# Up weights of the experts issued from ScalarE's queue

## What was changed

The up load moves out of SyncE's loop. ScalarE issues it, for tile j+4, behind its SiLU of the third token tile of tile j+1. The first three tiles of the first pass are still loaded whole by SyncE, and gate and down weights are as they were.

```diff
+        def load_half(eng, i, e, j):
+
+            src = a[("w_moe_gate", "w_moe_up")[i]][0, bass.ds(e, 1), :, STARTS[j]:STARTS[j] + WIDTHS[j]].rearrange(
+                "a (p c) n -> (a p) c n", c=KC)
+            eng.dma_start(gate_up_view(j)[:, i], src).then_inc(sem(f"g{j % RING}_loaded"), 16)
...
                 j %= NJ
-                view = gate_up_view(j)
-                for i, wt in enumerate(("w_moe_gate", "w_moe_up")):
-                    src = a[wt][0, bass.ds(e, 1), :, STARTS[j]:STARTS[j] + WIDTHS[j]].rearrange("a (p c) n -> (a p) c n", c=KC)
-                    sp.dma_start(view[:, i], src).then_inc(sem(f"g{j % RING}_loaded"), 16)
+                load_half(sp, 0, e, j)
+                if first:
+                    load_half(sp, 1, e, j)
...
+            def load_up(e, j, final):
+
+                if j < NJ or not final:
+                    load_half(act, 1, e + j // NJ, j % NJ)
...
                         if not alone:
                             chunks(act, "h_b", n, j)
                             silu(1, n, j + 1)
+                            load_up(n % NE, j + 1 + RING, final)
...
                 tokens(NE * k)
+                if k == 1:
+                    for b in range(TB):
+                        act.wait_ge(sem(f"y1{b}_gathered"), 16)
+                if k > 0:
+                    for j in range(RING):
+                        load_half(act, 1, 0, j)
                 for part in range(2):
                     silu(part, NE * k, 0)
+                load_up(0, RING, False)
```

## The program it belongs to

```python
def swiglu(h, w_gate, w_up, w_down):
    return (jax.nn.silu(h @ w_gate) * (h @ w_up)) @ w_down

def moe_swiglu(h, w_router, w_gate, w_up, w_down):
    ...
    y = jnp.zeros_like(h)
    for e in range(N_EXPERTS):          # 8 experts
        y = y + gates[..., e:e + 1] * swiglu(h, w_gate[e], w_up[e], w_down[e])
    return y
```

## Where the time went without the edit

| | |
|---|---|
| time, median of three | 1316.16 us |
| the profiled execution | 1315.89 us, span 1314.1 us |
| PE busy | 1252.7 us (95%) |
| ACT busy | 235.2 us (18%) |
| DVE busy | 257.6 us (20%) |
| moved by DMA | 361.13 MB, mean 275 GB/s |
| queue of SyncE (q1) | 349.75 MB, 72.8% of 16 engines |
| queue of ScalarE (q10) | 4.29 MB, 0.9% |

### Its profile

How to read it: one execution, slowest core, us unless ns; L and a number is a source line. 1 busy time by engine, 2 the same in 40 slices (tenths; PEclk the granted TensorE clock), 3 DMA queues, 4 the chain that set the end, 5 groups by cost and what they waited for, 6 DMA issues and landing times.

```text
span 1314.1 us, 25062 instructions
## 1 busy us (share of the span) xinstructions
PE 1252.7 (95%) x11592; PEld 706.3 (54%) x11592; DVE 257.6 (20%) x484; ACT 235.2 (18%) x490; POOL 26.4 (2%) x33
## 2 busy tenths in 40 slices
PE   7999999999998999799999999999999999999992
PEld 5866847888877786434434444444334434334341
DVE  2236334555531242300000000000000000000002
ACT  3123323444423240100000001000000101001001
POOL 1000000000001000000000000000000000000000
PEclk9999999999999999699999999999999999999997
DMA  7444137555242329659999999999999999999962
GB/s 292 144 160 141 46 122 231 173 171 206 95 161 72 122 98 350 240 203 332 361 394 378 394 390 381 394 384 374 395 376 385 395 369 393 395 367 394 395 242 79
DMA packets 173121, 361.13 MB, mean 275 GB/s; under 512 B 4616, under 2 KB 59184, under 8 KB 171344
## 3 DMA queue, kind: packets, MB, share of 16 engines
q1 hardware_dynamic: 167888, 349.75, 72.8%
q0 software_dynamic: 1568, 5.40, 1.3%
q10 hardware_dynamic: 3552, 4.29, 0.9%
HBM read 354.16 MB, written 5.24 MB: 274 GB/s over the span
## 4 chain that ended last, share of the span: by engine, by line
PE 79%; DMA 10%; SPq 7%; DVE 2%; issue 1%; ACT 0%; POOL 0%; ACTq 0%; POOLq 0%; DVEq 0%
PE bank L1456 18%; PE bank L1813 17%; DMA gate_up<-in_w_moe_up 10%; PE bank L1823 9%; PE bank L1855 8%; PE bank L1626 5%; PE bank L1628 5%; PE bank L1627 5%; PE bank L1858 4%; SPq L519 4%; SPq L529 3%; PE bank L1440 1%; PE bank L1833 1%; PE bank L1513 1%; PE bank L1873 1%
## 5 line engine op out<-in xcount | busy, mean ns | idle before, releaser
L1813 PE MATMUL bank<-gate_up,expert_tokens 128*32 128x512 f32 (+1 forms) x3072 | 314.7, 562 | 7.8 <-DMA gate_up<-in_w_moe_up 7.1
L1813 PEld LDWEIGHTS bank<-gate_up,expert_tokens 128*32 128x32 f32 x3072 | 98.1, 111 | 196.3 <-issue 170.3
L1855 PE MATMUL bank<-down,expert_out 128*32 128x512 f32 x1408 | 183.3, 592 | 0.4 <-ACT expert_out L851 0.4
L1823 PE MATMUL bank<-gate_up,expert_tokens 128*32 128x256 f32 (+1 forms) x3072 | 162.0, 363 | 0.0
L1337 DVE TENSOR_TENSOR expert_hidden<-expert_hidden,bank 128x256 f32<-128x256 f32 (+1 forms) x96 | 32.4, 337 | 651.1 <-ACT expert_hidden L817 494.5
L817 ACT ACTIVATE expert_hidden<-bank 128x256 f32<-128x256 f32 (+1 forms) x96 | 30.4, 317 | 648.1 <-PE bank L1813 507.6
L1823 PEld LDWEIGHTS bank<-gate_up,expert_tokens 128*32 128x32 f32 x3072 | 92.6, 110 | 56.0 <-issue 7.3
L1456 PE MATMUL bank<-raw,hT 128*128 128x384 f32 (+1 forms) x320 | 119.1, 530 | 0.5 <-ACT hT L568 0.3
L1858 PE MATMUL bank<-down,expert_out 128*32 128x256 f32 x1408 | 108.2, 379 | 0.0
L1858 PEld LDWEIGHTS bank<-down,expert_out 128*32 128x32 f32 x1408 | 45.8, 110 | 105.3 <-issue 105.3
L1456 PEld LDWEIGHTS bank<-raw,hT 128*128 128x128 f32 x320 | 60.1, 190 | 54.3 <-issue 31.1
(11 more groups left out here) (243 smaller groups left out, 933.4 us busy)
## 6 DMA issues: line engine op xcount, KB each, us to landing
gate_up<-in_w_moe_gate SPq DMA_DIRECT2D x40, 2048.0 KB, 18.6
gate_up<-in_w_moe_up SPq DMA_DIRECT2D x40, 2048.0 KB, 22.6
down<-in_w_moe_down SPq DMA_DIRECT2D x40, 2048.0 KB, 17.7
raw<-in_w_ff_gate SPq DMA_DIRECT2D x11, 1024.0 KB, 5.7
raw<-in_w_ff_up SPq DMA_DIRECT2D x11, 1024.0 KB, 8.2
raw<-in_w_ff_down SPq DMA_DIRECT2D x11, 1024.0 KB, 9.8
raw<-in_w_in_a SPq DMA_DIRECT2D x6, 1536.0 KB, 7.2
raw<-in_w_out SPq DMA_DIRECT2D x4, 2048.0 KB, 9.4
```

The costliest lines, as they stand in the source:

```text
L1813: last = mm(own(dst, q), e_xT[:, c, TILE * t:TILE * t + TILE], wt[:, :, c, half * hh:half * hh + half], start=(c == 0), stop=(c == KC - 1))
L1823: last = mm(own(dst, q), e_xT[:, c, 2 * TILE:CAP], wt[:, :, c, quarter * q:quarter * q + quarter], start=(c == 0), stop=(c == KC - 1))
L1855: mm(own(psum[Y_BANK], q), e_hT[:, lo:lo + TILE], wt[:, m_, 512 * half:512 * half + 512], **ends)
```

## Measured

About level: a run takes 0.32% more time than it did.

The changed kernel took 1320.42 us (median of 9 runs, 1318.63 to 1321.31) against 1315.62 us for the kernel before (9 runs beside them). The ratio is 1.0032, with a 95% interval of 1.0022 to 1.0042. The medians lie 4.8 us apart; by the ratio it is 4.2 us slower, between 2.9 and 5.5. Its profiled execution took 1320.7 us, with a span of 1318.9 us.

A forecast was written before the change was run, and what follows sets the result against it. The prediction took TensorE and the DMA engines to be near their limit together, with only 7.1 us of waits removable. About 5 us won and 5.4 us lent nearly cancel, leaving 1 us: 1316.2 - 1 = about 1315 us, range 1309 to 1321.

The forecast's parts named there:

- The early up loads fill idle transfer time at the start of the stage: Start of the expert stage: transfers at 232 GB/s against 385 lose 4.0 us; earlier up loads fill such gaps, perhaps 5 us.
- Each up load leaves about 5.2 us earlier: Expert stage: up loads no longer stand behind the down load that waits for tile j's down matmuls, 5.2 us.
- The up half of the next tile, 2 MB or 5.4 us, competes with the gate half that TensorE needs next: Expert stage: the earlier up half of the following tile takes 5.4 us of transfer at 385 GB/s beside the needed gate half.
- The two nearly cancel, and the last tiles come earlier: 1 us gained: Where transfers limit, 5 us won and 5.4 us lent nearly cancel for gate; only the last tiles come earlier, 1 us gained.
- The 7.1 us of waits are all that better delivery can remove: Whole expert stage: TensorE waits 7.1 us for up weights in 6 places; if all vanish, 1309 us.
- ScalarE might be blocked by the issue, or two streams might lower the rate: Expert stage: up issues block ScalarE (7.56 us on SyncE), or two streams cost 1% over 690 us; about 1323 us; slower 0.27.
- The range of 1309 to 1321 us: Whole kernel: the predicted time was 1315.0 us, expected to lie between 1309 and 1321 us.
- the three chances: Whole kernel: 0.32 for faster by over 0.2%, 0.41 for within 0.2%, 0.27 for slower by over 0.2%.

The follow-up runs named there:

- second profile of the kernel before: The kernel before the change, run again with no edit to get another profile of it; 1315.21 us (1 run).

## Looking back

### Why the prediction was wrong

The main cause of the measured 4.8 us is that the up loads of the last two tiles (4 and 5) of the last expert, in ScalarE's queue, took transfer time from the gate load of its tile 3, in SyncE's queue, which TensorE needed first. That gate load took 34.3 us from issue to landing. TensorE stood for 3.45 us in front of it, and the step to that tile (from the first SiLU of tile 2 to that of tile 3) took 21.20 us where an undisturbed one takes 16.09. With only those two up loads put back behind their gate loads in SyncE's queue, the gate load took 27.7 us, the step 16.09 us and the kernel 1314.85 us, which is level with the kernel before (ratio 0.9992, 0.9981 to 1.0004). With the other four up loads of that expert put back too it took 1312.46 us. With only the last expert's up loads in ScalarE's queue and all others as before, the kernel took 1320.78 us, as much as with all of them there, though in that kernel TensorE waited for gate halves from tile 0 of the last expert on.

Point by point:

- *The early up loads fill idle transfer time at the start of the stage, some 5 us of transfer.* Right. Against a kernel whose up loads were in ScalarE's queue too, but left 5 us later, the changed kernel had moved 2.0 MB more by 650 us, which is 5.2 us of transfer, and it was 3 us faster (1320.4 against 1323.4; 2 by the ratios to the kernel before). It did not give TensorE a lead that lasted. Counted from the first SiLU of the stage, the changed kernel was 1.4 us behind the kernel before at tile 1 of the last expert. At tile 2, behind a wait of the kernel before, it was 2.2 us ahead of that kernel's first profile and 0.2 us ahead of its second.
- *Each up load leaves about 5.2 us earlier, the time of the down matmuls that it no longer waits for.* True near the start of the stage only, where they left 6 to 7 us earlier. The median of the 45 loads is 10.6 us, and the last expert's tiles 4 and 5 left 16.2 and 13.4 us earlier. Before, SyncE was also held in its own issues, 7.5 us in the median for an up load, and ScalarE is not. The prediction had that hold only as something that might befall ScalarE, and not as something that the up loads escape.
- *The up half of the next tile, 2 MB or 5.4 us, competes with the gate half that TensorE needs next.* Right in kind, too small in size. The decisive gate load shared the engines with more than one later up load: with all of that of tile 4 (issued at 1221.99 us, landed after 22.1 us, at 1244.1) and part of that of tile 5 (issued at 1238.98 us), before the gate half of tile 3 landed at 1247.4. Putting both back made it land 6.5 us earlier.
- *The two nearly cancel, and the last tiles come earlier: 1 us gained.* This is the step that failed. The near cancelling held through most of the stage: up to tile 1 of the last expert the changed kernel was never more than 0.8 us ahead of the kernel before or 1.5 us behind it. But the last tiles did not come earlier. The last wait was at tile 3, with later up loads still beside its gate load. Only tile 5 had no later up load beside its gate load, and TensorE, delayed at tile 3, did not wait for tiles 4 and 5 at all. 2.2 us ahead at tile 2 became 2.9 us behind at tile 3 (0.2 ahead and 4.3 behind by the second profile of the kernel before). The sum had 1 us gained where 4.8 us were lost.
- *The 7.1 us of waits are all that better delivery can remove, which gives 1309 us at best.* Too small. This took for granted that a wait costs what it lasts. After the wait of 3.45 us the 64 matmuls took 8.52 us where they take 7.07. Wait and slow matmuls together, 3.45 + 1.45, are nearly the whole excess of 5.1 us. And with every wait for weights gone (one queue, gate and up loads issued ahead of the down load) the kernel took 1306.4 us, 9.4 us less than the 1315.8 us of the kernel before beside it, and its expert stage was 10.1 us shorter.
- *ScalarE might be blocked by the issue, or two streams might lower the rate, giving 1323 us.* Neither happened. The longest up issue was 653 ns. Late in the stage the engines moved 384 GB/s with two queues against 385 with one, and with seven of the eight experts' later up loads in ScalarE's queue the kernel took 1312.5 us, faster than before.
- *The range of 1309 to 1321 us* held the time, but only just. The forecast of 1315 us lay on the wrong side of the kernel before, and slower had the smallest of the three chances.

The sharing of the DMA engines can be read in the packets of the queues in two stretches of the changed kernel, 1217 to 1224 and 1224 to 1229 us (packets, MB, share of 16 engines):

```profile
q1 hardware_dynamic: 574, 1.63, 60.4%
q10 hardware_dynamic: 571, 1.14, 43.4%
...
q1 hardware_dynamic: 513, 1.32, 67.1%
q10 hardware_dynamic: 514, 0.66, 36.4%
```

SyncE's queue (q1) held gate and down loads that took 26 to 34 us from issue to landing. ScalarE's (q10) held the up loads of tiles 3 and 4, which took 17.7 and 22.1 us, and the stores of the seventh expert's rows. In these stretches each queue got the same number of packets. The Trainium skill says of this, in "DMA: Bandwidth & Descriptors", section "Queues, rings and completion order", that each DMA engine goes round the queues it has work for, one packet at a time. These packet counts agree. So a load in the emptier queue gets half of the packets at once, and the queue with the urgent work is held back for as long as the other has anything.

This also explains why a later issue does not mend the kernel. With each up load issued only behind the down matmuls that take 5 us, but still by ScalarE, it stood in an emptier queue beside a full one. The gate load of tile 3 then took 35.8 us, and the kernel 1323.4 us. Order and moment are two things. With all loads in SyncE's queue, and gate and up of the next tile issued early, ahead of the down load, TensorE waited for no weights at all and the kernel took 1306.4 us.

What stays open: no run left the up loads in ScalarE's queue and moved the gate loads ahead of the down load as well, so how much of the gain to 1306.4 us is owed to the single queue, and how much to the early gate loads, is not shown. And in the traces the stage explains 2.9 to 4.3 us, by the profile of the kernel before that one compares with. The rest lies ahead of the first expert SiLU, which stood between 563.98 and 565.84 us in eight traces. That this part is chance was made likely, not shown.

### What to carry to other kernels

Where transfers ran at their limit, the second queue added no rate (384 against 385 GB/s) but changed the order: what stood in the emptier queue overtook the urgent load in the fuller one. To issue a load earlier, put it earlier in the same queue, in the order in which the data are needed, and keep a second queue for loads that may not overtake anything that counts. When an issue moves to another engine, count what the first engine was held by, its own issues too, and not only the wait that the move is meant to avoid. When judging a wait, ask which is the last one with no slack behind it, and look for what shares the engines in the 30 us ahead of it.

### What the runs showed of the hardware beyond what was expected

- TensorE can lose more by a wait than the wait. Around the wait of 3.45 us of the changed kernel the busy time by stretch shows the granted clock falling:

```profile
1240.00:1245.00 5.00, 3.99 (x52) 1.37 (x44) 0.00 (x0) 0.00 (x0) 0.00 (x0) 1.00 1.04 391
1245.00:1250.00 5.00, 2.56 (x13) 0.60 (x16) 0.00 (x0) 0.00 (x0) 0.00 (x0) 0.70 1.05 383
1250.00:1255.00 5.00, 5.00 (x52) 1.48 (x48) 0.00 (x0) 0.00 (x0) 0.00 (x0) 0.96 1.04 378
```

  The clock was at its upper level (2.4 GHz, 1.00) until TensorE stood idle, averaged 0.70 over the 5 us with the wait in them, and so was at the lower level for part of them. The matmuls behind it took 8.52 us. After a wait of 0.68 us (to 1227.69 us, same kernel) they took 7.07. How long the wait was does not settle it. In one trace, that of the kernel with only the last expert's up loads on ScalarE, the longer of two waits left the matmuls at full speed (the granted clock of 1210 to 1220 us is 1.00) and the shorter one did not (0.66 in 1250 to 1255 us):

```profile
1214.65 7.07 PE L1828 MATMUL bank<-gate_up,expert_tokens 128*32 128x512 f32 x64 [2.84 <-DMA gate_up<-in_w_moe_gate]
...
1250.76 8.65 PE L1828 MATMUL bank<-gate_up,expert_tokens 128*32 128x512 f32 x64 [2.56 <-DMA gate_up<-in_w_moe_gate]
```

- Two queues with work each got the same number of packets within one per cent (574 and 571, 513 and 514), though the packets of the one carried up to twice the bytes.
- The same program differed by 2 us in one step from one profiled execution to the next (20.58 and 18.54 us to tile 2 of the last expert). Most of it is the clock behind the wait: 8.77 us of matmuls at a granted clock of 0.74 in 1225 to 1230 us, against 7.07 us at 1.00. One trace of each kernel does not fix a difference of that size inside the stage.
